# The depthwise convolution ahead of a linear recurrence: five vector operations, or five diagonal matrix products

## The chip, the cores and the metric

The program runs on the 8 cores of one Trainium2 chip, which form two dies of four cores. Each core has a matrix engine (TensorE, PE in the rows), a vector engine (VectorE, DVE), a scalar engine (ScalarE, ACT), GpSimd (POOL, which issues the weight loads here) and SyncE (SP, which issues the loads and stores of activations). Each engine runs its own instructions strictly in the order of the program and waits at semaphores for the others. The metric is the device time of the slowest core in microseconds.

## The reference, cut to what matters

One layer works on 16 short context sequences and 4 long latent sequences. Every position goes through a modulated norm and one input projection, whose columns are split into four parts, `xr`, `yr`, `u` and `v`. The part that matters here is `xr` (512 channels):

```python
xc = dw_conv(xr, p["lru_conv_w"], p["lru_conv_b"], LRU_CONV_LEFT)   # width 4, two taps to the left
hf = rglru_direction(xc, h0_fwd, ...)    # gates from xc, then a scan forward
hb = rglru_direction(xc, h0_bwd, ...)    # the same backward
o_lru = gelu(yr) * (hf + hb)
```

`dw_conv` computes `out[t] = b + sum_k w[k] * x[t + k - left]` with its own weights in each channel. Its result `xc` feeds the gates (two small matrix products per direction, then sigmoids, an exponential and a square root) and the scans. Everything else (a spatial gating branch, the output projection, the gated feed-forward block with its own width-3 convolution, the norms) is not touched by the change.

## The kernel before, in words

A core has two context sequences of 256 positions, handled together as one tile of 512 columns (the prompt), and one direction of half a latent sequence: of its 2048 positions it needs all four tiles of 512 for the states and finishes two of them. Channels lie on the 128 partitions, positions in the free dimension, so the 512 channels are four chunks, `c` = 0 to 3. Matrix products take bf16 weights from a ring of six slots (`wring`), which POOL refills as TensorE frees them.

`A` is an f32 buffer [128, 4, 2052] that holds `xr` with its padding. `conv_tile` makes one convolution: in each chunk one `tensor_scalar` (centre tap times weight, plus bias) and four `scalar_tensor_tensor` (the other taps; the reversed cores need a fifth tap, so all have five, one of them with weight zero), f32 from SBUF to SBUF into `S`, then a cast to bf16 into `H`. After each chunk it yields. It runs five times: once for the prompt, and for the latent tiles 3, 2, 0 and 1.

`lru_dir` makes one direction of one tile: for each of two halves (two chunks each) the gate products (`gw`), two tanh and one exponential on ScalarE and a square on VectorE; then the square roots; then per half the scans on VectorE.

The order of the work is the order in which the generators are advanced. The prompt runs straight through: projection of `xr`, `conv_tile`, modulation products (`csil` with `wada`), `lru_dir` forward, more modulation, `lru_dir` backward. Later `interleave` (line 272) advances the rest of the prompt (`phase_b2`) as the main generator and, four steps at each of its yields, `sample_front`: first the four chunks of the convolution of tile 3, then three rounds of `merge`, in each of which the steps of a direction of one tile alternate with the four chunks of the convolution of the next tile. Half 0's gates come first, then chunk 0, half 1's gates, chunk 1, the square roots, chunk 2, half 0's scans, chunk 3, half 1's scans. A round here means one of these three, and a step the convolution of one chunk; `out-proj` is the output projection of the prompt (8 products per output chunk), which runs between the rounds' steps.

PSUM results rotate through six banks (`bank`). Operations of all kinds are recorded by helpers: L218 is every matrix product, L226 every ScalarE activation, L229 every `scalar_tensor_tensor`, L233 every `tensor_tensor`, L239 every `tensor_scalar` with two operations, L436 the cast of the convolution, L486 and L490 the scans.

Of the kernel before, what the change touches and what calls it, by code (L numbers as in the profile page):

```python
# [9 lines left out]
ALU = mybir.AluOpType  # L10
# [116 lines left out]
def build_program():  # L127
    ws = _build(None)
    return _build(ws)


def _build(wsched):
    nc = bass.Bass("TRN2", target_bir_lowering=False)
    P = Prog()
# [3 lines left out]
    def dram(name, shape, kind="ExternalInput", dt=F32):  # L138
        return nc.dram_tensor(name, list(shape), dt, kind=kind).ap()
# [77 lines left out]
    def mm(out, lhsT, rhs, start, stop, reads, writes):  # L217
        P.op("pe", lambda e: e.matmul(out, lhsT=lhsT, rhs=rhs, start=start, stop=stop), reads, writes)  # L218

    def act(out, in_, func, reads, writes, bias=None, scale=None):  # L220
        kw = {}
        if bias is not None:
            kw["bias"] = bias
        if scale is not None:
            kw["scale"] = scale
        P.op("act", lambda e: e.activation(out=out, in_=in_, func=func, **kw), reads, writes)  # L226

    def stt(out, in0, scalar, in1, op0, op1, reads, writes):
        P.op("dve", lambda e: e.scalar_tensor_tensor(out=out, in0=in0, scalar=scalar, in1=in1, op0=op0, op1=op1),  # L229
             reads, writes)  # L230
# [54 lines left out]

    P.op("sp", lambda e: e.dma_start(out=pp[:], in_=pp_d), (), ["pp"], dma="const")
    P.op("sp", lambda e: e.dma_start(out=cvec[:], in_=cvec_d), (), ["cvec"], dma="const")
    P.op("sp", lambda e: e.dma_start(out=bsrow[:], in_=bsrow_d), (), ["bsrow"], dma="const")
    P.op("pool", lambda e: e.dma_start(out=gw[:].rearrange("p a b -> p (a b)"), in_=gw_d), (), ["gw"], dma="constb")
    P.op("pool", lambda e: e.dma_start(out=wsT[:].rearrange("p a b -> p (a b)"), in_=ws_d), (), ["wsT"], dma="constb")  # L290
    P.op("dve", lambda e: e.memset(ones_bf[:], 1.0), (), ["ones_bf"])
# [13 lines left out]

    _bb = bank()
    for g in range(4):
        mm(ps[:, _bb, g * 128:g * 128 + 128], ones_row[0:1, :], bsrow[0:1, g * 128:g * 128 + 128], True, True,
           ["ones_row", "bsrow"], [("ps", _bb)])
    act(bsbc[:].rearrange("p g q -> p (g q)"), ps[:, _bb, :], AF.Copy, [("ps", _bb)], ["bsbc"])  # L310


# [101 lines left out]
        xr_back(XT, rb, v, hslot, akeys, seqs)  # L414

    def conv_tile(akeys, segs, xc_slot, xset=0):
        two = len(segs) == 2
        if two:
            (_, ln0, ac0), (_, _, ac1) = segs
            pitch = ac1 - ac0  # L420
        for c in range(4):
            rk = ["pp", "Apad"] + [("A", c, t) for t in akeys]

            def src(tap):
                if two:
                    return A[:, c, ac0 - 2 + tap:ac0 - 2 + tap + 2 * pitch].rearrange("p (s l) -> p s l", l=pitch)[:, :, 0:ln0]
                (tc, ln, ac) = segs[0]
                return A[:, c, ac - 2 + tap:ac - 2 + tap + ln]

            dstv = S[:, xc_slot + c, :].rearrange("p (s l) -> p s l", l=ln0) if two else S[:, xc_slot + c, :]  # L430
# [436 lines left out]
```

How the kernel before makes its waits and increments, by code:

```python
            def body(e, mine=mine, ename=ename):  # L102
                waited = {}
                for o in mine:
                    tg = {}
                    for d in o.waits:
                        k, v = target(d)
                        if v > tg.get(k, 0):
                            tg[k] = v
                    for k, v in tg.items():
                        if waited.get(k, 0) < v:
                            e.wait_ge(sems[k], v)
                            waited[k] = v
                    ins = o.emit(e)
                    if o.signal:
                        key = ("dma", o.dma) if o.dma is not None else ("eng", o.eng)
                        ins.then_inc(sems[key], 16 if o.dma is not None else 1)
                if ename == "sp":
                    for k in final_wait_keys:
                        kk = ("dma", k)
                        if kk in totals:
                            e.wait_ge(sems[kk], totals[kk])
```

## Time and profile before

| | us |
|---|---|
| median of 2 runs (982.47 to 983.73) | 983.1 |
| the profiled execution | 983.7 |
| its span, slowest core (core 7) | 982.2 |
| spans of the eight cores | 972.6 to 982.2 |
| TensorE busy in the span | 670.5 |
| VectorE busy | 587.3 |
| ScalarE busy | 433.1 |
| granted TensorE clock, mean by core | 0.81 to 0.83 |

A share of 1.0 of the granted clock is 2.4 GHz, 0.5 is 1.2 GHz. Busy shares are means over stages that have different limits: the first 435 us (norms, the prompt, the convolutions and the scans) have a half idle TensorE, the rest is the feed-forward blocks, where TensorE is busy nearly throughout.

### The profile page before, as it was taken

To read this page: it belongs to the slowest core of one execution; us is meant where nothing else is said; L and a number is where in the kernel's file an instruction comes from. 1 tells how busy PE (TensorE), PEld (TensorE's weight loads), DVE (VectorE), ACT (ScalarE), POOL (GpSimd) and SP (SyncE) were. 2 spreads that over 40 slices of the span, in tenths; PEclk is the share of its full clock that TensorE was granted. 3 is DMA by queue.
4 is the path that set the end of the run, shared out by engine and by line. 5 is a ranking of instruction groups with operands and counts; after the bars stand their busy time and mean duration, and the time that the engine had idled before them with its cause. 6 is when DMAs were issued, how large, how long until landed. Compare 5 with 4: busy or idle time off the path is not lost.

```text
span 982.2 us, 10937 instructions; the slowest of 8 cores (972.6 to 982.2 us)
## 1 busy us (share of the span) xinstructions
PE 670.5 (68%) x3080; PEld 283.2 (29%) x3080; DVE 587.3 (60%) x872; ACT 433.1 (44%) x651; POOL 95.5 (10%) x184
## 2 busy tenths in 40 slices
PE   0262536568334232379998995799979957999793
PEld 0121211114101011024333452244434522444341
DVE  3058722228678898599994135599951344899612
ACT  1237444564553538834551153555420534655302
POOL 1110100000000000001111210011112100111110
PEclk9995656758656566579998996899999977999897
DMA  8699993224201011038875997499769974898582
GB/s 164 111 161 171 144 229 125 88 86 77 52 1 27 17 21 22 1 64 132 144 117 93 152 173 207 83 153 151 131 96 151 179 208 86 137 155 144 81 129 86
DMA packets 37852, 111.65 MB, mean 114 GB/s; under 512 B 3361, under 2 KB 3617, under 8 KB 37794
## 3 DMA queue, kind: packets, MB, share of 16 engines
q0 software_dynamic: 25920, 87.70, 55.5%
q1 hardware_dynamic: 11874, 23.26, 7.1%
q8 instruction: 27, 0.44, 0.2%
q14 instruction: 31, 0.25, 0.1%
HBM read 192.33 MB, written 6.30 MB: 202 GB/s over the span
## 4 chain that ended last, share of the span: by engine, by line
PE 42%; DVE 29%; issue 10%; ACT 8%; DMA 8%; DVEq 1%; ACTq 0%; SPq 0%
PE psum_all L218 42%; DVE sb_S L229 20%; DMA sb_S<-xs 4%; DMA sb_S<-xp 3%; ACT sb_H L226 3%; ACT sb_S L226 2%; DVE sb_S L233 2%; ACT psum_all L226 2%; DVE sb_A L490 1%; DVE sb_S L490 1%; DMA sb_wring<-wada 1%; DVE sb_H L229 1%; ACT L226 1%; DVEq L112 1%; DVE sb_A L486 1%
## 5 line engine op out<-in xcount | busy, mean ns | idle before, releaser
L218 PE MATMUL psum_all<-sb_H,sb_wring 128*128 128x512 bf16 x2272 | 563.9, 406 | 71.5 <-ACT sb_H L226 37.0
L218 PEld LDWEIGHTS psum_all<-sb_H,sb_wring 128*128 128x128 bf16 x2272 | 229.8, 102 | 402.7 <-issue 177.3
L229 DVE SCALAR_TENSOR_TENSOR sb_S<-psum_all,sb_pp,sb_S 128x504 f32<-128x504 f32 (+1 forms) x288 | 207.4, 740 | 23.1 <-ACT sb_S L226 7.7
L226 ACT ACTIVATE sb_H<-sb_S 128x512 bf16<-128x512 f32 x112 | 63.7, 622 | 234.9 <-PE psum_all L218 111.3
L218 PE MATMUL psum_all<-sb_H,sb_ones_bf 128*128 128x512 bf16 x112 | 46.0, 484 | 106.4 <-ACT sb_H L226 105.5
L226 ACT ACTIVATE sb_S<-psum_all,sb_pp 128x512 f32<-128x512 f32 x144 | 104.5, 768 | 12.4 <-PE psum_all L218 12.2
L229 DVE SCALAR_TENSOR_TENSOR sb_S<-psum_all,sb_modT,sb_S 128x512 f32<-128x512 f32 x48 | 35.8, 749 | 119.6 <-PE psum_all L218 115.9
L229 DVE SCALAR_TENSOR_TENSOR sb_S<-sb_S,sb_w,psum_all 128x512 f32<-128x512 f32 x64 | 45.2, 745 | 91.2 <-ACT sb_H L226 68.0
L226 ACT ACTIVATE sb_S<-sb_S 128x512 f32<-128x512 f32 x72 | 45.5, 632 | 120.4 <-DVE sb_S L229 120.4
L218 PE MATMUL psum_all<-sb_H,sb_gw 128*128 128x512 bf16 x64 | 27.2, 545 | 98.4 <-DVE sb_S L229 47.2
L253 POOL DMA_DIRECT2D sb_wring<-wup x72 | 38.0, 528 | 439.0 <-PE psum_all L218 439.0
L229 DVE SCALAR_TENSOR_TENSOR sb_S<-sb_A,sb_pp,sb_S 128x512 f32<-128x512 f32 x80 | 60.1, 751 | 8.4
L233 DVE TENSOR_TENSOR sb_H<-sb_S 128x512 bf16<-128x512 f32 x72 | 49.8, 692 | 9.0 <-ACT sb_S L226 1.5
L226 ACT ACTIVATE sb_H<-sb_S,sb_modT 128x512 bf16<-128x512 f32 x64 | 44.2, 725 | 24.4 <-DVE sb_S L229 24.4
L226 ACT ACT_TABLE_LOAD x33 | 42.3, 1283 | 27.0 <-DVE sb_S L229 12.0
L218 PEld LDWEIGHTS psum_all<-sb_H,sb_ones_bf 128*128 128x128 bf16 x112 | 11.3, 101 | 139.4 <-issue 134.8
L229 DVE SCALAR_TENSOR_TENSOR sb_S<-sb_S 128x512 f32<-128x512 f32 x64 | 43.7, 683 | 9.1 <-ACT sb_S L226 5.2
L226 ACT ACTIVATE sb_S<-sb_S,sb_lamh 128x512 f32<-128x512 f32 x32 | 26.1, 816 | 50.9 <-DVE sb_S L490 20.5
L229 DVE SCALAR_TENSOR_TENSOR sb_H<-sb_S,sb_pp,psum_all 128x512 bf16<-128x512 f32 x24 | 16.3, 742 | 42.4 <-ACT psum_all L226 42.4
L218 PEld LDWEIGHTS psum_all<-sb_H,sb_gw 128*128 128x128 bf16 x64 | 7.1, 112 | 115.0 <-issue 113.5
L253 POOL DMA_DIRECT2D sb_wring<-wdn x48 | 25.3, 528 | 141.9 <-PE psum_all L218 141.9
L233 DVE TENSOR_TENSOR sb_S<-sb_S 128x512 f32<-128x512 f32 x44 | 28.9, 686 | 14.7 <-ACT sb_S L226 13.4
(57 smaller groups left out, 340.0 us busy)
## 6 DMA issues: line engine op xcount, KB each, us to landing
sb_wring<-wup POOLq DMA_DIRECT2D x72, 512.0 KB, 6.2
sb_wring<-wdn POOLq DMA_DIRECT2D x48, 384.0 KB, 5.6
sb_wring<-wada POOLq DMA_DIRECT2D x24, 512.0 KB, 15.0
sb_S<-xs SPq DMA_DIRECT2D x6, 2048.0 KB, 9.6
sb_wring<-win POOLq DMA_DIRECT2D x22, 512.0 KB, 10.2
sb_wring<-wout POOLq DMA_DIRECT2D x12, 512.0 KB, 9.3
sb_S<-xp SPq DMA_DIRECT2D x2, 2048.0 KB, 21.9
ys<-sb_S SPq DMA_DIRECT2D x2, 2048.0 KB, 16.0
```

What stands on the lines that cost most here:

```text
L112: e.wait_ge(sems[k], v)
L218: P.op("pe", lambda e: e.matmul(out, lhsT=lhsT, rhs=rhs, start=start, stop=stop), reads, writes)
L226: P.op("act", lambda e: e.activation(out=out, in_=in_, func=func, **kw), reads, writes)
L229: P.op("dve", lambda e: e.scalar_tensor_tensor(out=out, in0=in0, scalar=scalar, in1=in1, op0=op0, op1=op1), reads, writes)
L233: P.op("dve", lambda e: e.tensor_tensor(out=out, in0=in0, in1=in1, op=op), reads, writes)
L253: P.op("pool", lambda e: e.dma_start(out=wring[:, s, 0:nel], in_=src_ap), (), [("w", s)], dma=("w", s))
L486: P.op("dve", lambda e, dst=dst, a_=AS_ + i, b_=TI_ + i, tc=tc, ln=ln, ini=ini: e.tensor_tensor_scan(out=dst[:, tc:tc + ln], data0=S[:, a_ ...
L490: P.op("dve", lambda e, dst=dst, a_=AS_ + i, b_=TI_ + i, tc=tc, ln=ln, ini=ini: e.tensor_tensor_scan(out=dst[:, tc:tc + ln][:, ::-1], data ...
```

## The change

The five vector operations of a step are replaced by five matrix products. A 128x128 identity is loaded once into `ident` (SP). In each chunk VectorE first multiplies it by the five columns of tap weights, which gives five diagonal f32 matrices in `dg`; TensorE multiplies each with the shifted f32 columns of `A` and accumulates the five in one PSUM bank (for the prompt's two sequences, two groups of five with 256 columns each); VectorE then adds the bias while it copies the bank to `S`, and casts as before. There is one `dg` for all chunks. To make room, the `bsrow` row moves into a part of `S`. The host code passes the identity; the input `bsrow` is the same.

```diff
+    ident = sb("ident", [128, 128])
+    dg = sb("dg", [128, 5, 128])
     ones_row = sb("ones_row", [1, 128])
-    bsrow = sb("bsrow", [1, 512])
...
-    P.op("sp", lambda e: e.dma_start(out=bsrow[:], in_=bsrow_d), (), ["bsrow"], dma="const")
+    P.op("sp", lambda e: e.dma_start(out=S[0:1, 16, :], in_=bsrow_d), (), [("S", 16)], dma="const")
+    P.op("sp", lambda e: e.dma_start(out=ident[:], in_=ident_d), (), ["ident"], dma="const")
...
     def conv_tile(akeys, segs, xc_slot, xset=0):
-        two = len(segs) == 2
...
         for c in range(4):
-            rk = ["pp", "Apad"] + [("A", c, t) for t in akeys]
...
-            ts(dstv, src(2), pcol("cw", 2 * 4 + c), pcol("cb", c), ALU.mult, ALU.add, rk, [("S", xc_slot + c)])
-            for tap in (0, 1, 3, 4):
-                stt(dstv, src(tap), pcol("cw", tap * 4 + c), dstv, ALU.mult, ALU.add, rk + [("S", xc_slot + c)],
-                    [("S", xc_slot + c)])
+            for tap in range(5):
+                ts(dg[:, tap, :], ident[:], pcol("cw", tap * 4 + c), None, ALU.mult, None, ["pp", "ident"], [("dg", tap)])
+            b = bank()
+            rk = ["Apad"] + [("A", c, t) for t in akeys]
+            for (tc, ln, ac) in segs:
+                for tap in range(5):
+                    mm(ps[:, b, tc:tc + ln], dg[:, tap, :], A[:, c, ac - 2 + tap:ac - 2 + tap + ln],
+                       tap == 0, tap == 4, [("dg", tap)] + rk, [("ps", b)])
             xb_ = XCB + 4 * xset + c
+            ts(S[:, xc_slot + c, :], ps[:, b, :], pcol("cb", c), None, ALU.add, None, [("ps", b), "pp"], [("S", xc_slot + c)])
             P.op("dve", lambda e, c=c, xb_=xb_: e.tensor_copy(out=H[:, xb_, :], in_=S[:, xc_slot + c, :]),
                  [("S", xc_slot + c)], [("H", xb_)])
             yield
```

On VectorE, two steps of tile 3's convolution stood like this before (the marks in brackets are the semaphores that a row waits for; s2 is VectorE's own):

```order
L239 TENSOR_SCALAR sb_S<-sb_A,sb_pp 128x512
L229 SCALAR_TENSOR_TENSOR sb_S<-sb_A,sb_pp,sb_S 128x512 [waits s2] x4
L436 CAST sb_H<-sb_S 128x512 [waits s2]
L239 TENSOR_SCALAR sb_S<-sb_A,sb_pp 128x512
L229 SCALAR_TENSOR_TENSOR sb_S<-sb_A,sb_pp,sb_S 128x512 [waits s2] x4
L436 CAST sb_H<-sb_S 128x512 [waits s2]
```

and stand like this now (s4 is TensorE's semaphore):

```order
L239 TENSOR_SCALAR sb_dg<-sb_ident,sb_pp 128x128 x5
L239 TENSOR_SCALAR sb_S<-psum_all,sb_pp 128x512 [waits s4]
L431 CAST sb_H<-sb_S 128x512 [waits s2]
L239 TENSOR_SCALAR sb_dg<-sb_ident,sb_pp 128x128 x5
L239 TENSOR_SCALAR sb_S<-psum_all,sb_pp 128x512 [waits s4]
L431 CAST sb_H<-sb_S 128x512 [waits s2]
```

The copy that waits for TensorE stands directly behind the five diagonals of its own chunk, and the next chunk's diagonals stand behind it.

On TensorE, the prompt's stage stood like this before, from the `xr` projection on:

```order
L218 MATMUL psum_all<-sb_H,sb_wring 128x512 x32
L218 MATMUL psum_all<-sb_csil,sb_wring 128x2 x64
L218 MATMUL psum_all<-sb_H,sb_gw 128x512 x8
L218 MATMUL psum_all<-sb_csil,sb_wring 128x2 x64
L218 MATMUL psum_all<-sb_H,sb_gw 128x512 x8
```

and now:

```order
L220 MATMUL psum_all<-sb_H,sb_wring 128x512 x32
L220 MATMUL psum_all<-sb_A,sb_dg 128x256 x40
L220 MATMUL psum_all<-sb_csil,sb_wring 128x2 x64
L220 MATMUL psum_all<-sb_H,sb_gw 128x512 x8
L220 MATMUL psum_all<-sb_csil,sb_wring 128x2 x64
L220 MATMUL psum_all<-sb_H,sb_gw 128x512 x8
```

All four chunks' convolutions stand between the whole projection and the first modulation and gate products.

Later on TensorE, from the latent tiles' and the prompt's `u` projections over the `v` projection (128x256) and the first round's gates to the spatial gating (`wsT`), before:

```order
L218 MATMUL psum_all<-sb_H,sb_wring 128x512 x96
L218 MATMUL psum_all<-sb_wring,sb_H 128x256 x64
L218 MATMUL psum_all<-sb_H,sb_gw 128x512 x8
L218 MATMUL psum_all<-sb_wsT,sb_H 128x128 x16
L218 MATMUL psum_all<-sb_H,sb_ones_bf 128x512 x4
```

and now:

```order
L220 MATMUL psum_all<-sb_H,sb_wring 128x512 x96
L220 MATMUL psum_all<-sb_A,sb_dg 128x512 x20
L220 MATMUL psum_all<-sb_wring,sb_H 128x256 x64
L220 MATMUL psum_all<-sb_H,sb_gw 128x512 x4
L220 MATMUL psum_all<-sb_A,sb_dg 128x512 x5
L220 MATMUL psum_all<-sb_H,sb_gw 128x512 x4
L220 MATMUL psum_all<-sb_A,sb_dg 128x512 x5
L220 MATMUL psum_all<-sb_wsT,sb_H 128x128 x16
```

Tile 3's four steps now stand ahead of the `v` projection, and half 1's gates stand behind chunk 0 of the round.

## Rows read from the trace of the kernel before

**Rows 1.** The page: busy time of three engines; the chain's shares by engine.

```profile
PE 670.5 (68%) x3080; PEld 283.2 (29%) x3080; DVE 587.3 (60%) x872; ACT 433.1 (44%) x651; POOL 95.5 (10%) x184
PE 42%; DVE 29%; issue 10%; ACT 8%; DMA 8%; DVEq 1%; ACTq 0%; SPq 0%
```

**Rows 2.** Busy time by stretch (start:end, length, engines with counts, granted clock, DMA).

```profile
63.00:82.00 19.00, 10.65 (x93) 4.86 (x91) 15.89 (x27) 9.82 (x17) 3.19 (x6) 0.79 1.04 171
...
250.00:366.00 116.00, 39.53 (x103) 12.26 (x102) 97.12 (x145) 51.93 (x72) 1.58 (x3) 0.57 0.13 23
```

**Rows 3.** The chain of waits: start, us, what; two of its pieces.

```profile
64.67 0.76 DVE sb_S L229
...
227.58 21.17 PE psum_all L218 x121
```

**Rows 4.** Groups of instructions by form: count | busy us, mean ns | idle before.

```profile
L239 DVE TENSOR_SCALAR sb_S<-sb_A,sb_pp 128x512 f32<-128x512 f32 x20 | 10.8, 540 | 2.6 <-ACT sb_A L226 2.6
...
L233 DVE TENSOR_TENSOR sb_S<-psum_all,sb_bsbc 128x512 f32<-128x512 f32 x12 | 8.2, 683 | 0.0
...
L237 DVE TENSOR_SCALAR sb_hba<-sb_pp 128x8 f32<-128x8 f32 x1 | 0.2, 165 | 0.0
```

**Rows 5.** Timeline, a cast with the gate products behind it, then a whole step.

```profile
304.84 0.43 DVE L436 CAST sb_H<-sb_S 128x512 bf16<-128x512 f32 x1
...
305.52 1.01 PE L218 MATMUL psum_all<-sb_H,sb_gw 128*128 128x512 bf16 x2 [4.89 <-DVE sb_H L436]
...
307.05 0.53 DVE L239 TENSOR_SCALAR sb_S<-sb_A,sb_pp 128x512 f32<-128x512 f32 x1
...
307.69 3.32 DVE L229 SCALAR_TENSOR_TENSOR sb_S<-sb_A,sb_pp,sb_S 128x512 f32<-128x512 f32 x4
...
311.11 0.43 DVE L436 CAST sb_H<-sb_S 128x512 bf16<-128x512 f32 x1
311.45 0.54 DVE L239 TENSOR_SCALAR sb_S<-sb_A,sb_pp 128x512 f32<-128x512 f32 x1
```

**Rows 6.** The only f32 products (`bsrow`): by tile (min/median/max ns), and three in time.

```profile
L218 PE MATMUL psum_all<-sb_bsrow,sb_ones_row x8: 416/416/547, 7.1 to 8.7; 1*128 1x128 f32 x8
...
7.62 0.84 PE L218 MATMUL psum_all<-sb_bsrow,sb_ones_row 1*128 1x128 f32 x3
```

**Rows 7.** Timeline of bf16 products: 128 columns; 512 columns in two stretches.

```profile
257.04 0.58 PE L218 MATMUL psum_all<-sb_wsT,sb_H 128*128 128x128 bf16 x4 [0.90 <-ACT sb_S L226]
...
346.51 3.62 PE L218 MATMUL psum_all<-sb_H,sb_wring 128*128 128x512 bf16 x8
...
505.23 3.61 PE L218 MATMUL psum_all<-sb_H,sb_wring 128*128 128x512 bf16 x16 [0.20 <-DVE sb_S L229]
```

**Rows 8.** Timeline of TensorE: two unbroken stretches from a pause, three restarts after idle time.

```profile
61.71 8.59 PE L218 MATMUL psum_all<-sb_H,sb_wring 128*128 128x512 bf16 x26 [0.49 <-ACT sb_H L226]
...
187.24 7.28 PE L218 MATMUL psum_all<-sb_H,sb_wring 128*128 128x512 bf16 x26 [0.49 <-ACT sb_H L226]
...
526.60 4.00 PE L218 MATMUL psum_all<-sb_H,sb_wring 128*128 128x512 bf16 x9 [3.44 <-DVE sb_H L233]
...
626.06 0.38 PE L218 MATMUL psum_all<-sb_H,sb_wring 128*128 128x512 bf16 x1 [3.35 <-ACT sb_H L226]
```

**Rows 9.** Timeline of the prompt's gates on ScalarE, and a later modulation group.

```profile
72.99 1.28 ACT L226 ACT_TABLE_LOAD   x1 [1.72 <-PE psum_all L218]
...
74.28 0.69 ACT L226 ACTIVATE sb_S<-psum_all,sb_hba 128x512 f32<-128x512 f32 x1
...
76.36 0.68 ACT L226 ACTIVATE sb_S<-psum_all,sb_hba 128x512 f32<-128x512 f32 x1
...
86.79 2.56 ACT L226 ACTIVATE sb_S<-sb_S,sb_pp 128x512 f32<-128x512 f32 x4
...
100.53 1.89 PE L218 MATMUL psum_all<-sb_csil,sb_wring 128*128 128x2 bf16 x64
```

**Rows 10.** Timeline of the `v` projection's start, and the last cast of tile 3's convolution.

```profile
241.58 7.15 PE L218 MATMUL psum_all<-sb_wring,sb_H 128*128 128x256 bf16 x64
...
243.82 0.43 DVE L436 CAST sb_H<-sb_S 128x512 bf16<-128x512 f32 x1
```

More of the change, by code:

```diff
@@ L145, in _build @@
     bsrow_d = dram("bsrow", [1, 512])
+    ident_d = dram("ident", [128, 128])
     gw_d = dram("gw", [128, 16 * 128])
@@ L307, in _build @@
     for g in range(4):
-        mm(ps[:, _bb, g * 128:g * 128 + 128], ones_row[0:1, :], bsrow[0:1, g * 128:g * 128 + 128], True, True,
-           ["ones_row", "bsrow"], [("ps", _bb)])
+        mm(ps[:, _bb, g * 128:g * 128 + 128], ones_row[0:1, :], S[0:1, 16, g * 128:g * 128 + 128], True, True,
+           ["ones_row", ("S", 16)], [("ps", _bb)])
     act(bsbc[:].rearrange("p g q -> p (g q)"), ps[:, _bb, :], AF.Copy, [("ps", _bb)], ["bsbc"])
@@ L416, in conv_tile @@
     def conv_tile(akeys, segs, xc_slot, xset=0):
-        two = len(segs) == 2
-        if two:
-            (_, ln0, ac0), (_, _, ac1) = segs
-            pitch = ac1 - ac0
         for c in range(4):
-            rk = ["pp", "Apad"] + [("A", c, t) for t in akeys]
[L424 to L430, printed above, removed]
-            ts(dstv, src(2), pcol("cw", 2 * 4 + c), pcol("cb", c), ALU.mult, ALU.add, rk, [("S", xc_slot + c)])
-            for tap in (0, 1, 3, 4):
-                stt(dstv, src(tap), pcol("cw", tap * 4 + c), dstv, ALU.mult, ALU.add, rk + [("S", xc_slot + c)],
-                    [("S", xc_slot + c)])
+            for tap in range(5):
[6 more added lines that the diff above has]
+                       tap == 0, tap == 4, [("dg", tap)] + rk, [("ps", b)])
             xb_ = XCB + 4 * xset + c
+            ts(S[:, xc_slot + c, :], ps[:, b, :], pcol("cb", c), None, ALU.add, None, [("ps", b), "pp"], [("S", xc_slot + c)])
             P.op("dve", lambda e, c=c, xb_=xb_: e.tensor_copy(out=H[:, xb_, :], in_=S[:, xc_slot + c, :]),
@@ L838 @@
             "xs": np.ascontiguousarray(xs.T), "xp": np.ascontiguousarray(xp.reshape(512, 1024).T),
-            "pp": pp, "cvec": cvec, "bsrow": np.ascontiguousarray(bs.reshape(1, 512)),
+            "pp": pp, "cvec": cvec, "ident": ident, "bsrow": np.ascontiguousarray(bs.reshape(1, 512)),
             "gw": gwm.reshape(128, 2048), "wsT": wsT,
```

## The prediction

> **What bounds the kernel now.** I read the page first [rows 1]. No engine is full over the span, and the chain of waits is TensorE for 42% of it and VectorE for 29%, so the question is which of the two ends last in the stages that hold the convolution. The stretches [rows 2] answer it. In the prompt's convolution, 63 to 82 us, VectorE is busy 15.89 of 19 us; in the latent one, 250 to 366 us, 97.12 of 116, while TensorE has 39.53 and a granted clock of 0.57. The chain [rows 3] runs through the prompt's convolution: all 16 `scalar_tensor_tensor` of it are pieces like the one at 64.67, and so are the 48 of the three rounds. One convolution is not on it: that of tile 3, whose four steps end on VectorE with the cast at 243.82 [rows 10] while the chain lies on TensorE for 21.17 us from 227.58, through the projections.
>
> So of 20 steps 16 are on the path and 4 are free. A step lasts 4.40 us, from the start of one centre tap at 307.05 to the next at 311.45 [rows 5]; on the path that makes 16 x 4.40 = 70 us. The change can win no more than this, and it begins to cost where TensorE was the one waited for.
>
> **The price of one new product.** Operands are f32 on both sides. The trace has only four such products, of 128 columns, and they leave eight records: two for each product. Three in a row take 0.84 us, one alone 0.416 [rows 6], so a record every 0.212 us and a product every 0.42. A bf16 product of 512 columns passes every 0.43 us at 1.2 GHz, since six more than the two of rows 5 take 3.62 - 1.01 us, and every 0.215 at 2.4 GHz, (3.61 - 0.38) / 15 [rows 5, 7, 8]. A quarter of 0.43 is 0.11 for 128 columns, and the four of 128 in 0.58 us agree [rows 7]. An f32 product therefore costs about four bf16 ones of its width. At 512 columns I take four times as well: 1.72 us at 1.2 GHz, 0.86 at 2.4; five taps 8.6 or 4.3. The ends: one pass (1.1 at 2.4 GHz, 2.15 at 1.2), if the f32 extra were a fixed cost that does not grow with columns; four passes, all at 1.2 GHz, 8.6. Four is nearest to the only f32 row.
>
> The Trainium skill says the same of longer products ("FP8 and Floating Point Precision", section TensorE Precision Notes): true f32 takes four passes through the array, for the pairs of high and low halves. By it the cheaper rivals below fall away and the sum stays; the rows at 128 columns agree, none here shows 512.
>
> **The clock.** Both levels occur. In an unbroken stretch that starts low the rise is seen in the pace: 26 products in 8.59 us are 25 x 0.215 + 0.38 plus 2.8 us, that is 13 products at the low level, 5.7 us; the 26 in 7.28 us give 7 products, 3.1 us [rows 8]. I take 4.4. After 3.35 us of idleness one product still has the short record of 0.38, after 3.44 in another place nine take 4.00 us, all low [rows 8]. The gaps between neighbouring steps will be shorter (2 us, below), so I let a step that follows a step directly run at 2.4 GHz (4.3 us), and one that follows a longer pause start low: 4.4 us there are 2.56 taps, the other 2.44 take 2.1, together 6.5 us.
>
> **What stands around the products in a step.** VectorE must finish the first diagonal: 0.165 us for 8 columns and 0.54 for 512 [rows 4], by a line through both 0.25 for 128. Then the signal to TensorE: 0.25 (cast over at 305.27, gate product at 305.52, [rows 5]); the last product's end, 0.38 - 0.215 = 0.17; the signal back, 0.25 again; the copy from PSUM with the bias, between 0.54 (`tensor_scalar` from SBUF) and 0.75, where I take 0.68 of the `tensor_tensor` that reads PSUM [rows 4]; 0.10 to the cast and 0.34 from its start to the next operation [rows 5]. Sum 2.04, call it 2.0; by the ends, 1.8 to 2.4. The other four diagonals run beside TensorE's first tap; if that cover went, they would add about 1 us.
>
> Nothing overlaps two steps: the copy stands directly behind its own diagonals on VectorE and waits for the last tap, and behind it stand the next diagonals, for which TensorE's next taps wait. A step is 4.3 + 2.0 = 6.3 us, or 8.5 from a low start, against 4.40.
>
> **Stage by stage.** *Prompt.* Before, the steps began beside the projection (the first tap of the chain is at 64.67, [rows 3]), and the gates of the first chunks ran beside the later steps: ScalarE began with them at 72.99 [rows 9]. Now all convolution products stand behind all of the projection, which ends at 61.71 + 8.59 = 70.3 [rows 8], and the gates behind the convolution. It goes 70.1 + 4 x 4.3 + 3 x 2.0 = 93.3; the 64 modulation products, 1.9, make 95.2; the first gate product 0.4; then ScalarE's table load 1.28, four chunks of 2.08 (74.28 to 76.36) and a table load again: 106.5, where the square roots begin. They began at 86.79 [rows 9]: **+19.7 us**, although VectorE's work got smaller. POOL's loads behind the moved `csil` wait with them; the stage behind shifts as a whole, so I add nothing.
>
> *Tile 3.* Its products stand between the `u` and the `v` projection on TensorE, whose path this is; TensorE waits there 4 x 4.3 + 3 x 2.0 = **+23.2 us** from 241.58 on [rows 10]. VectorE's relief is worth nothing, it was idle behind its four steps anyway.
>
> *Three rounds*, 12 steps. Chunk 0 follows the scans and chunk 3 a pair of scans, pauses of over 4 us, so I give these a low start; chunks 1 and 2 follow closer. 6 x 8.5 + 6 x 6.3 = 88.8, less 12 x 4.40 = 52.8: **+36**. Half 1's gates now stand behind chunk 0 on TensorE; ScalarE's work on them ran under the convolution before. From the last tap to the second square it is 0.8 + 0.69 + 0.75 + 2.08 + 0.69 = 5.0 us, where the copy, the cast and the squares alone need 2.7: +2.3 in each round, **+7**. Each round also has an out-proj group behind chunk 3's taps, 8 x 0.215 = 1.7, plus signals, against 1.1 of copy and cast: **+1** each, 3.
>
> SP's queue gets the identity's 64 KB ahead of the prompt's 2 MB tile, a 32nd of it; I cost that and the `bsrow` move at nothing, and it would be a 32nd of that tile's load.
>
> Sum: 19.7 + 23.2 + 36 + 7 + 3 = 89. The profiled execution took 983.7 us (span 982.2), 0.6 above the median of 983.1. 983.7 + 89 = **1073 us**, 9% slower.
>
> **Rivals.**
> - *The clock starts low in every step.* For it: the stretch from 250 to 366 us has 0.57 before, and the gate and out-proj products there run low. Against it: gaps of 2 us, shorter than the 3.35 that it outlived. All steps 8.5: prompt +28.5, tile 3 +32, rounds 12 x 4.1 + 10 = 59: 1103 us. Chance 0.22.
> - *It never rises.* f32 work counting for less is not excluded by any row. Steps 10.6: prompt 36.9, tile 3 40.4, rounds 74 + 10: 1145 us. Chance 0.10.
> - *Half the price* (two records, each streaming its columns once, 0.43 or 0.86 us a tap). Prompt 11, tile 3 14.6, rounds 10 + 10: 1029 us. Chance 0.09. Against it: the 0.212 us per record of 128 columns, twice what 128 columns need.
> - *One pass, so not slower:* the f32 extra at 128 columns would be a fixed cost. Five taps 1.1 or 2.15 us, steps 3.1 or 4.2: prompt +7, tile 3 +10, rounds 6 x -1.3 + 6 x -0.2 = -9, gates and out-proj still 7: 999 us, within 2%. It decides from a step below some 3.5 us on. Chance 0.05.
> - *The copy is never waited for,* so that VectorE has only 2 us of work a step: 16 x -2.4 = -39, 945 us. It would need taps of 0.1 us, below any row. Chance 0.02.
>
> **The numbers.** Main forecast 0.52 (with all steps at the high level it gives 1060, with the dearer copies and diagonals 1081). The range 1020 to 1125 holds it, the low starts and half the price, and leaves out the clock that never rises and the two cheapest cases, 0.17 in all. Beyond 2%, which is what a measurement here can tell from no change: faster 0.02, same 0.05, slower 0.93.
>
> **What would show it.** A diagonal product of 512 columns as two records, together 0.86 or 1.72 us apart from the next; VectorE idle some 4 to 6 us before each copy from PSUM, with TensorE as what ended it; the first square root of the prompt near 106 us; the `v` projection starting some 43 us later than 241.58 (20 from the prompt, 23 of its own); the granted clock of the rounds above 0.57. Wrong would be the forecast if the records are a quarter as long, if the rounds' clock stays at 0.5, or if VectorE is found copying without a wait.

## The result: 9.6% slower, and the profile after

The changed kernel takes **1076.8 us** (median of 12 runs), the kernel before 982.5 beside it (10 runs): ratio 1.0956, 95% interval 1.091 to 1.1003. The forecast was 1073 us, the range 1020 to 1125. In two of these 12 runs, and in one run each of e2, e4, e5, e8 and e11 below, one die ran at a lower clock; the ratios leave these runs out, and so do the times given for those five (with it e5 is 996.9 us, as later expectations have it).

The page of the changed kernel answers to [rows 1, 4]: span, busy times, the chain, and two groups of instructions (busy us, mean ns of one | idle us of the engine just before them, and what ended most of it). The helpers lie two lines further down than in the kernel before: L220 is every matrix product, L228 ScalarE's activations, L231 every `scalar_tensor_tensor`, L235 every `tensor_tensor`, and L239 now every `tensor_scalar` with one operation.

```profile
span 1073.7 us, 11458 instructions; the slowest of 8 cores (1066.7 to 1073.7 us)
PE 757.6 (71%) x3320; PEld 330.7 (31%) x3320; DVE 553.9 (52%) x892; ACT 432.3 (40%) x651; POOL 95.3 (9%) x184
PE 49%; DVE 23%; issue 10%; ACT 8%; DMA 8%; DVEq 1%; ACTq 0%; SPq 0%
L220 PE MATMUL psum_all<-sb_A,sb_dg 128*128 128x512 f32 (+1 forms) x240 | 111.1, 620 | 77.4 <-DVE sb_dg L239 77.4
L239 DVE TENSOR_SCALAR sb_S<-psum_all,sb_pp 128x512 f32<-128x512 f32 x20 | 15.0, 751 | 124.5 <-PE psum_all L220 124.5
```

VectorE has 33 us less work than before, and the kernel is 94 us longer. The last two rows show the exchange: TensorE sits idle for 77.4 us until a diagonal is written, VectorE for 124.5 us until the products are done. The two engines take turns.

Tile 3 is the cleanest place to read one step. TensorE's timeline of that stage (start, us, then the instruction, in brackets the idle time before it and what ended it):

```profile
260.72 4.46 PE L220 MATMUL psum_all<-sb_A,sb_dg 128*128 128x512 f32 x10
267.01 4.53 PE L220 MATMUL psum_all<-sb_A,sb_dg 128*128 128x512 f32 x10 [1.84 <-DVE sb_dg L239]
273.38 4.53 PE L220 MATMUL psum_all<-sb_A,sb_dg 128*128 128x512 f32 x10 [1.84 <-DVE sb_dg L239]
279.75 4.53 PE L220 MATMUL psum_all<-sb_A,sb_dg 128*128 128x512 f32 x10 [1.84 <-DVE sb_dg L239]
284.12 7.15 PE L220 MATMUL psum_all<-sb_wring,sb_H 128*128 128x256 bf16 x64
```

The same stretch on VectorE, from the first burst's end to the next diagonals:

```profile
265.29 0.75 DVE L239 TENSOR_SCALAR sb_S<-psum_all,sb_pp 128x512 f32<-128x512 f32 x1 [18.09 <-PE psum_all L220]
266.14 0.43 DVE L431 CAST sb_H<-sb_S 128x512 bf16<-128x512 f32 x1
266.48 1.06 DVE L239 TENSOR_SCALAR sb_dg<-sb_ident,sb_pp 128x128 f32<-128x128 f32 x5
```

Five products leave ten records, two each. From burst to burst it is 6.37 us: taps of 4.53 less 0.17 for the last one's end, plus 2.0 of copy, cast, first diagonal and signals. The `v` projection starts 23.4 us after the first burst; against 241.58 of [rows 10] it is 42.5 us late.

In the prompt (TensorE's and ScalarE's rows, the same layout) the gates and the square roots wait for the last chunk:

```profile
71.54 4.48 PE L220 MATMUL psum_all<-sb_A,sb_dg 128*128 128x256 f32 x20
78.27 6.24 PE L220 MATMUL psum_all<-sb_A,sb_dg 128*128 128x256 f32 x20 [2.25 <-DVE sb_dg L239]
86.35 4.56 PE L220 MATMUL psum_all<-sb_A,sb_dg 128*128 128x256 f32 x20 [1.84 <-DVE sb_dg L239]
92.75 4.56 PE L220 MATMUL psum_all<-sb_A,sb_dg 128*128 128x256 f32 x20 [1.84 <-DVE sb_dg L239]
...
99.61 1.28 ACT L228 ACT_TABLE_LOAD   x1 [26.95 <-PE psum_all L220]
110.58 2.56 ACT L228 ACTIVATE sb_S<-sb_S,sb_pp 128x512 f32<-128x512 f32 x4
```

The first square root comes at 110.58, before at 86.79 [rows 9]. ScalarE had been idle for 26.95 us. These are rows of two different cores, the slowest of each kernel; as the mean of the eight cores the first square root moves by 21.1 us (from 85.9 to 107.0).

The rounds' bursts are of both kinds. The four of the second round:

```profile
362.02 6.39 PE L220 MATMUL psum_all<-sb_A,sb_dg 128*128 128x512 f32 x10 [7.88 <-DVE sb_dg L239]
374.29 4.53 PE L220 MATMUL psum_all<-sb_A,sb_dg 128*128 128x512 f32 x10 [3.29 <-DVE sb_dg L239]
380.66 4.53 PE L220 MATMUL psum_all<-sb_A,sb_dg 128*128 128x512 f32 x10 [1.84 <-DVE sb_dg L239]
393.96 7.49 PE L220 MATMUL psum_all<-sb_A,sb_dg 128*128 128x512 f32 x10 [7.04 <-DVE sb_dg L239]
```

After a pause of 7 to 8 us a burst starts at the low level (1.2 GHz); after 3.29 and 1.84 these two do not. Of the twelve, three last 4.53 us and nine 5.96 to 7.53, together 73.2. By stretches (us, busy us and instructions of PE, PEld, DVE, ACT, POOL; then the granted clock, DMA share, GB/s) the stage of the rounds no longer keeps VectorE busy for 97.12 of 116 us as in [rows 2]:

```profile
300.00:366.00 66.00, 34.51 (x80) 14.03 (x79) 30.81 (x61) 18.27 (x25) 0.00 (x0) 0.73 0.00 0
366.00:430.00 64.00, 38.79 (x92) 15.66 (x90) 27.82 (x60) 21.11 (x29) 1.06 (x2) 0.84 0.10 17
```

No engine is half busy but TensorE, and that at 52% and 61%: a chain of hand-overs. The granted clock went up, from 0.57 to 0.73 and 0.84.

### The profile page after: what moved, and what is told of

Read it like the earlier page. It is cut to its first block, busy times and chain, and to the rows that moved or that the text cites. A ratio compares the mean times of both kernels' runs of the same rounds, so it can differ in the third digit from the quotient of the medians.

```text
span 1073.7 us, 11458 instructions; the slowest of 8 cores (1066.7 to 1073.7 us)
## 1 busy us (share of the span) xinstructions
PE 757.6 (71%) x3320; PEld 330.7 (31%) x3320; DVE 553.9 (52%) x892; ACT 432.3 (40%) x651; POOL 95.3 (9%) x184
## 4 chain that ended last, share of the span: by engine, by line
PE 49%; DVE 23%; issue 10%; ACT 8%; DMA 8%; DVEq 1%; ACTq 0%; SPq 0%
PE psum_all L220 49%; DVE sb_S L231 14%; ACT sb_H L228 4%; DMA sb_S<-xs 3%; DMA sb_S<-xp 3%; ACT sb_S L228 2%; DVE sb_S L235 2%; DMA sb_wring<-wada 2%; ACT psum_all L228 1%; DVE sb_A L485 1%; DVE sb_A L481 1%; DVE sb_S L485 1%; ACT L228 1%; DVE sb_H L231 1%; DVE sb_S L239 1%
## 5 line engine op out<-in xcount | busy, mean ns | idle before, releaser
L220 PE MATMUL psum_all<-sb_H,sb_wring 128*128 128x512 bf16 x2272 | 549.9, 399 | 69.8 <-ACT sb_H L228 34.9
L220 PEld LDWEIGHTS psum_all<-sb_H,sb_wring 128*128 128x128 bf16 x2272 | 225.9, 101 | 391.2 <-issue 158.5
L231 DVE SCALAR_TENSOR_TENSOR sb_S<-psum_all,sb_pp,sb_S 128x504 f32<-128x504 f32 (+1 forms) x288 | 207.4, 740 | 22.5 <-ACT sb_S L228 6.8
L220 PE MATMUL psum_all<-sb_A,sb_dg 128*128 128x512 f32 (+1 forms) x240 | 111.1, 620 | 77.4 <-DVE sb_dg L239 77.4
L228 ACT ACTIVATE sb_H<-sb_S 128x512 bf16<-128x512 f32 x112 | 63.7, 621 | 233.0 <-PE psum_all L220 109.9
L220 PE MATMUL psum_all<-sb_H,sb_ones_bf 128*128 128x512 bf16 x112 | 44.7, 468 | 96.3 <-ACT sb_H L228 94.5
L228 ACT ACTIVATE sb_S<-psum_all,sb_pp 128x512 f32<-128x512 f32 x144 | 104.3, 768 | 9.0 <-PE psum_all L220 8.7
L231 DVE SCALAR_TENSOR_TENSOR sb_S<-psum_all,sb_modT,sb_S 128x512 f32<-128x512 f32 x48 | 36.0, 750 | 119.3 <-PE psum_all L220 114.0
L228 ACT ACTIVATE sb_S<-sb_S 128x512 f32<-128x512 f32 x72 | 45.4, 631 | 123.0 <-DVE sb_S L231 123.0
L220 PEld LDWEIGHTS psum_all<-sb_A,sb_dg 128*128 128x128 f32 x240 | 52.3, 225 | 132.5 <-issue 129.8
L231 DVE SCALAR_TENSOR_TENSOR sb_S<-sb_S,sb_w,psum_all 128x512 f32<-128x512 f32 x64 | 45.0, 745 | 86.6 <-ACT sb_H L228 65.1
L239 DVE TENSOR_SCALAR sb_S<-psum_all,sb_pp 128x512 f32<-128x512 f32 x20 | 15.0, 751 | 124.5 <-PE psum_all L220 124.5
L235 DVE TENSOR_TENSOR sb_H<-sb_S 128x512 bf16<-128x512 f32 x72 | 49.8, 692 | 8.7 <-ACT sb_S L228 1.5
L228 ACT ACTIVATE sb_H<-sb_S,sb_modT 128x512 bf16<-128x512 f32 x64 | 44.1, 725 | 23.5 <-DVE sb_S L231 23.5
L220 PEld LDWEIGHTS psum_all<-sb_H,sb_ones_bf 128*128 128x128 bf16 x112 | 11.2, 100 | 128.2 <-issue 123.5
L231 DVE SCALAR_TENSOR_TENSOR sb_S<-sb_S 128x512 f32<-128x512 f32 x64 | 43.7, 683 | 9.9 <-ACT sb_S L228 5.3
L220 PE MATMUL psum_all<-sb_H,sb_gw 128*128 128x512 bf16 x64 | 20.8, 443 | 34.8 <-DVE sb_S L231 19.1
L235 DVE TENSOR_TENSOR sb_S<-sb_S 128x512 f32<-128x512 f32 x44 | 29.5, 688 | 28.6 <-ACT sb_S L228 27.4
L231 DVE SCALAR_TENSOR_TENSOR sb_H<-sb_S,sb_pp,psum_all 128x512 bf16<-128x512 f32 x24 | 16.3, 743 | 42.0 <-ACT psum_all L228 42.0
```

The source lines that it names most:

```text
L235: P.op("dve", lambda e: e.tensor_tensor(out=out, in0=in0, in1=in1, op=op), reads, writes)
```

## The experiments

Two theories at the start. *Price:* the four passes of an f32 product make the step long. *Turns:* each step is one unbroken chain from VectorE to TensorE and back, whatever a pass costs. First the stages were set apart and each suspect taken out alone. In all versions with bf16 diagonals the weights are rounded to bf16 and the products see only the upper 16 bits of `xr`, in the stages that run on TensorE.

**One pass (e1).** All 20 steps as in the change, with bf16 operands.

```diff
-    dg = sb("dg", [128, 5, 128])
+    dg = sb("dg", [128, 5, 128], BF16)
...
-   mm(..., dg[:, tap, :], A[:, c, ac - 2 + tap:ac - 2 + tap + ln], ...
+   mm(..., dg[:, tap, :], ahi(c, ac - 2 + tap, ln), ...   # the bf16 upper half of each f32
```

> Changed part of the computation: the diagonals are bf16 and the products read only the upper 16 bits of each f32 element of A (so xr cut to bf16), everything else, order and waits included, as in the change. Theory (the price is four passes of every tap, plus about 2 us of handing over in each step): five taps fall from 4.4 to 1.1 us at the high clock and from 8.6 to 2.15 at the low one. Prompt about -15, tile 3 -13, the twelve steps of the rounds -45 to -58, since their products lasted 73 us together: 990 to 1006 us, so still slower than before by 1 to 2%. Rival (the handing over and the order of the queues cost, the taps' length is secondary): above 1045 us. Rival (f32 or not is the same price per column): no change, 1077.

1010.3 us, ratio 1.0279 (1.025 to 1.0309). The passes are worth 66 us (the bursts got 70.5 us shorter, 111.1 to 40.6), and the kernel is still slower than before, and slower than expected. Its tile 3, on TensorE:

```profile
250.78 1.30 PE L220 MATMUL psum_all<-sb_A,sb_dg 128*128 128x512 bf16 x5
253.92 1.29 PE L220 MATMUL psum_all<-sb_A,sb_dg 128*128 128x512 bf16 x5 [1.84 <-DVE sb_dg L239]
257.05 2.29 PE L220 MATMUL psum_all<-sb_A,sb_dg 128*128 128x512 bf16 x5 [1.84 <-DVE sb_dg L239]
261.18 2.29 PE L220 MATMUL psum_all<-sb_A,sb_dg 128*128 128x512 bf16 x5 [1.84 <-DVE sb_dg L239]
263.27 9.07 PE L220 MATMUL psum_all<-sb_wring,sb_H 128*128 128x256 bf16 x64
```

The pauses are the same 1.84 us, but the bursts shrank from 4.5 to 1.3 us, and now the clock fell: the third burst takes 2.29 us and the `v` projection 9.07 instead of 7.15. On five of the eight cores it fell in the third burst, on two in the fourth, and the `v` projection took 7.54 to 9.07 us; on the eighth all four bursts took 1.3.

**Products a step ahead in the prompt and tile 3 (e2).** A second set of five f32 diagonals, and chunk c+1's products issued before chunk c's copy; the rounds unchanged.

```diff
         for c in range(4):
+            if c not in banks:
+                products(c)
+            if ahead and c < 3:
+                products(c + 1)       # diagonals into the other set, then the five products
```

> Same computation. In the prompt's convolution and in tile 3's, the next chunk's diagonals (a second set) and products are issued ahead of this chunk's copy, so TensorE need not wait for VectorE between chunks; the rounds stay as in the change. Theory: the pauses of TensorE between chunks go, 2.25 + 1.84 + 1.84 us in the prompt and 3 x 1.84 in tile 3, together -11 us: 1066 us; the taps' 4.4 us stay. Rival (the handing over is hidden or is not on the path of these two stages): 1077.

1061.3 us, ratio 1.0798 (1.0769 to 1.0826), 15 us better than the change, where 11 had been expected. In tile 3 TensorE does not wait any more (`sb_S` holds a part of the second set):

```profile
253.22 4.46 PE L221 MATMUL psum_all<-sb_A,sb_dg 128*128 128x512 f32 x10
257.51 3.60 PE L221 MATMUL psum_all<-sb_A,sb_S 128*128 128x512 f32 x8
...
270.39 7.15 PE L221 MATMUL psum_all<-sb_wring,sb_H 128*128 128x256 bf16 x64
```

17.2 us instead of 23.4: the three hand-overs of 2.0 are gone, the taps of 4.3 stay.

**The stages apart (e3, e4).** e3 puts the prompt's convolution back on VectorE, e4 the prompt's and tile 3's (`conv_dve` is the `conv_tile` of before).

```diff
-    drain(conv_tile([0, 1], pseg, XC))
+    drain(conv_dve([0, 1], pseg, XC))                         # e3 and e4
-            return conv_tile([max(t - 1, 0)...
+            f = conv_dve if t == 3 else conv_tile             # e4
+            return f([max(t - 1, 0)...
```

> Same computation, the prompt's convolution back on VectorE, tile 3's and the rounds' on TensorE. Theory (the prompt costs 20 us because its gates queue behind all its products on TensorE): 1054 to 1060 us. Rival (the loads behind it are the bound of that stage, so its delay is swallowed by then): above 1070.

> Same computation, the prompt's and tile 3's convolution back on VectorE, only the twelve steps of the rounds on TensorE. Theory: tile 3 costs its full 23 us on TensorE's path, so 23 less than the kernel with only the prompt's back: 1031 to 1037 us, and the rounds alone cost 46 to 54 us against before. Rival (tile 3's products only fill a pause): 1050 or more.

1057.0 us (ratio 1.0755, 1.0728 to 1.0782) and 1031.9 (1.0493, 1.0469 to 1.0516), both as expected. So of the loss the prompt has 20 us (1076.8 - 1057.0), tile 3 has 25, and the rounds 48 (1031.9 less 984.3 of the kernel before beside them). The traces agree for the rounds: from the start of the `v` projection to the start of the last scan, called the rounds' stage from here on, the kernel before takes 186.2 us (mean of the eight cores of the profiled execution, as in all figures of the stage) and e4 236.0.

**The rounds with one pass (e5).** e4 with e1's operands.

> Prompt's and tile 3's convolution on VectorE as before the change; the rounds' twelve steps on TensorE in one pass (bf16 diagonals, upper halves of A), in the change's order with its waits. Theory (a step is the handing over plus the taps, and the bursts are too short for the high clock): 1.9 + 2.3 = 4.2 us a step against 4.4 on VectorE, half 1's gates behind chunk 0 and out-proj behind chunk 3 still cost some 3 us a round: 986 to 994 us, within 2% of before. Rival (only the f32 passes cost, matrix products are otherwise free beside VectorE): 950 us or less.

995.0 us, ratio 1.0116 (1.0078 to 1.0155), a little above what was expected: 37 us of the rounds' 48 went with the passes (in the stage 41 of 50, at 195.3 us), for bursts that got 44 us shorter (71.3 to 27.0). And 12 steps with bursts of 2.3 us are still no cheaper than 4.40 us of vector work each.

**Everything that might help, at once (e6).** e5 with all 20 diagonals built once at the start, the next chunk's products issued a step ahead, two PSUM banks of their own (the others rotate through four meanwhile), and the cast on ScalarE.

```diff
+    for i in range(20):                       # once, at the start
+        ts(diag(i), ident[:], pcol("cw", i), None, ALU.mult, None, ["pp", "ident"], ["dgall"])
...
+            for j in (i, i + 1):
+                if j < 12 and j not in conv_ready:
+                    conv_ready[j] = conv_products(conv_seq[j][1], conv_seq[j][0])
...
-            P.op("dve", lambda e, ...: e.tensor_copy(out=H[:, xb_, :], in_=S[:, xc_slot + c, :]), ...
+            act(H[:, xb_, :], S[:, xc_slot + c, :], AF.Copy, ...
```

> As the run with the rounds in one pass, but all 20 diagonals are built once at the start (bf16), the products of the next chunk are issued a step ahead (two PSUM banks of their own), and the cast goes to ScalarE; VectorE keeps the copy with the bias. Theory (what the rounds lose is the handing over; without it VectorE, which ends last there, has 0.85 instead of 4.4 us a step, 12 x 3.55 = 43 us at most, of which ScalarE's gates, about as long as what is left, take some back): 945 to 965 us, faster than before. Rival (ScalarE's gates are the true bound of the rounds): 975 or more.

959.9 us, ratio 0.9754 (0.9733 to 0.9775): faster than both. Four edits at once do not say which one did it.

**A clock kept up by filler (e7).** e1 with eight unneeded products behind each of the first three bursts of tile 3.

```diff
+            for _ in range(fill if c < 3 else 0):             # fill = 8 in tile 3
+                mm(ps[:, 7, :], dg[:, 4, :], H[:, HK, :], True, True, ...)
```

> The one-pass kernel with, in tile 3's convolution, eight products of 512 columns whose result nobody reads behind each of the first three chunks, in the 1.84 us in which TensorE waits for VectorE. Theory (in the one-pass kernel the clock fell after two chunks because TensorE worked too little between, not because one pause was long): the clock stays high, the five taps of chunks 2 and 3 last 1.3 instead of 2.3 us and the v projection 7.15 instead of 9.07: 3 to 4 us less than the one-pass kernel, 1006 to 1007. Rival (the pauses alone decide, the clock falls again): the same or up to 3 us more.

1012.4 us, ratio 1.0283 (1.0257 to 1.031): no gain in the whole, against the 1006 to 1007 that were expected. In its place the filler did its work, on all eight cores:

```profile
252.36 1.30 PE L220 MATMUL psum_all<-sb_A,sb_dg 128*128 128x512 bf16 x5
253.50 1.89 PE L220 MATMUL psum_all<-sb_H,sb_dg 128*128 128x512 bf16 x8
...
261.79 1.29 PE L220 MATMUL psum_all<-sb_A,sb_dg 128*128 128x512 bf16 x5
262.92 7.15 PE L220 MATMUL psum_all<-sb_wring,sb_H 128*128 128x256 bf16 x64
```

From the first burst to the end of the `v` projection it is 17.7 us on every core, in e1 17.7 to 21.6, 19.9 on average. But in this profile tile 3 began 2.9 us later than in e1's (mean of the cores), before any filler ran. The 2.2 us are shown in this stage, in one execution of each kernel, and not in the median; what took them back stays open.

**Taking e6 apart (e8, e9, e10).** e8 is the kernel before with only the rounds' cast on ScalarE. e9 is e6 with the cast back on VectorE. e10 is e6 without the issue ahead (`for j in (i,)` for `for j in (i, i + 1)`).

> The kernel before with one edit: in the three rounds the bf16 cast of a chunk runs on ScalarE (12 casts), the convolution stays on VectorE. Theory: the gain of the version with products a step ahead comes from the convolution leaving VectorE, and the cast is worth its own 12 times 0.35 to 0.43 us on VectorE at most: 979 to 985 us against some 984. Rival: the cast on ScalarE alone explains that version: 960 to 965. Third: ScalarE is busy with gates when the cast is due, so the gate products start later: 985 to 995.

> The version that beat both kernels (one pass, products a step ahead, rounds only, 959.85 us) with the cast back on VectorE. Theory: the products issued ahead carry the gain, the cast adds its 12 times 0.35 to 0.43 us to VectorE: 962 to 966. Rival: the cast's place carries the gain: 980 or more. Third: the cast on ScalarE stood in the gates' way: 953 to 959.

> The same version with one edit: the five products of a chunk are issued in their own step instead of a step ahead; the 20 diagonals still built once, the cast on ScalarE, one pass. Theory: the order of issue carries much of the gain. From the version with serial steps (996.86) 12 steps times 5 diagonals of 0.25 us (15 us) and 12 casts of 0.35 to 0.43 (5 us) come off, which leaves 975 to 980. Rival: diagonals and cast were the whole of it and the issue ahead is worth nothing: 958 to 964.

e8: 991.1 us, ratio 1.0071 (1.0049 to 1.0094), slightly slower, as its third theory had it. e9: 951.8 (0.9668, 0.9643 to 0.9693), nearest to its third theory, so the cast on ScalarE cost e6 some 8 us. In e8 ScalarE waits for the chunk's vector operations to do the cast, half 1's gates stand behind it in ScalarE's order, and VectorE in turn waits for them with the squares:

```profile
305.74 0.63 ACT L226 ACTIVATE sb_H<-sb_S 128x512 bf16<-128x512 f32 x1 [5.86 <-DVE sb_S L229]
307.96 0.69 DVE L233 TENSOR_TENSOR sb_S<-sb_S 128x512 f32<-128x512 f32 x1 [2.31 <-ACT sb_S L226]
310.01 0.69 DVE L233 TENSOR_TENSOR sb_S<-sb_S 128x512 f32<-128x512 f32 x1 [1.36 <-ACT sb_S L226]
```

e10: 955.7 (0.971, 0.9686 to 0.9733), where 975 to 980 had been expected. My theory that the issue ahead carries the gain fell: without it the time is no worse. Left are the diagonals that stay, and the banks.

**Only the diagonals that stay (e11).** e5 with one edit; banks, cast and order of issue as in e5.

```diff
+    for i in range(20):                       # once, at the start
+        ts(diag(i), ident[:], pcol("cw", i), None, ALU.mult, None, ["pp", "ident"], ["dgall"])
...
-            for tap in range(5):
-                ts(dg[:, tap, :], ident[:], pcol("cw", tap * 4 + c), None, ALU.mult, None, ["pp", "ident"], [("dg", tap)])
...
-                    mm(..., dg[:, tap, :], ahi(c, ac - 2 + tap, ln), ..., [("dg", tap)] + rk, ...
+                    mm(..., diag(tap * 4 + c), ahi(c, ac - 2 + tap, ln), ..., ["dgall"] + rk, ...
```

> The version with one pass and serial steps in the rounds (996.86) with one edit: the 20 bf16 diagonals are built once at the start and stay, so no burst of products waits for VectorE to write its diagonals. Banks, cast and order of issue as there. Theory: the diagonals pinned every burst behind VectorE's queue, and TensorE runs ahead by itself once they stay; nearly the whole gap to 952 to 956 closes: 950 to 962. Rival: the two PSUM banks of their own carry it: 978 to 985, since only 12 times 5 builds of 0.25 us (15 us) come off.

**948.8 us, ratio 0.9663 (0.9639 to 0.9687)**, the lowest time, level with e9 within the noise, and 46 us under e5 (4.5 points by the ratios). The rounds' stage fell from 195.3 to 150.7 us. The 60 builds were 12.7 us of VectorE work; the rest are waits. The grouped rows of the rounds' products and of the copy, first e5:

```profile
L220 PE MATMUL psum_all<-sb_A,sb_dg 128*128 128x512 bf16 x60 | 27.0, 609 | 61.3 <-DVE sb_dg L239 61.3
L239 DVE TENSOR_SCALAR sb_S<-psum_all,sb_pp 128x512 f32<-128x512 f32 x12 | 9.0, 751 | 21.2 <-PE psum_all L220 21.2
```

and e11 (eight of its 20 diagonals lie in `sb_S`):

```profile
L220 PE MATMUL psum_all<-sb_A,sb_dg 128*128 128x512 bf16 x36 | 13.8, 505 | 21.0 <-DVE sb_S L239 14.4 <-DVE sb_S L231 5.5 <-ACT sb_S L228 1.1
L220 PE MATMUL psum_all<-sb_A,sb_S 128*128 128x512 bf16 x24 | 10.4, 523 | 0.0
L239 DVE TENSOR_SCALAR sb_S<-psum_all,sb_pp 128x512 f32<-128x512 f32 x12 | 8.9, 744 | 0.4 <-PE psum_all L220 0.4
```

VectorE waited 21.2 us for the products and now 0.4, with the same products in the same order. In the stage of the profiled core this accounts for nearly all of the gain: of 44.9 us, 12.7 are the builds, 20.8 these waits, and 9.8 other waits of VectorE that got shorter (for the gates, at the squares, 18.4 to 12.7 us; for the out-proj products 4.8 to 0.7). A burst that needs nothing from VectorE's queue runs while VectorE is in its scans, and its result lies ready when the copy's turn comes. One burst in e11's timeline, and on VectorE a scan and then the copy of this burst's result, which does not wait:

```profile
280.70 1.44 PE L220 MATMUL psum_all<-sb_A,sb_dg 128*128 128x512 bf16 x3 [6.86 <-DVE sb_S L239]
281.94 1.05 PE L220 MATMUL psum_all<-sb_A,sb_S 128*128 128x512 bf16 x2
...
286.42 1.28 DVE L516 TENSOR_TENSOR_SCAN sb_S<-sb_S,sb_pp 128x512 f32<-128x512 f32 x1
...
289.13 0.74 DVE L239 TENSOR_SCALAR sb_S<-psum_all,sb_pp 128x512 f32<-128x512 f32 x1
```

**The work of four passes, without the turns (e12).** e9 with each burst issued four times over into the same bank, the last one counting.

```diff
+        for rep in range(4):
             for tap in range(5):
                 mm(ps[:, b, :], diag(tap * 4 + c), ahi(c, t * T + tap, T), tap == 0, tap == 4, rk, [("ps", b)])
```

> The fastest version (951.84: resident diagonals, one pass, cast on VectorE, rounds only) with each burst of five products issued four times over into the same bank, the last one counting: TensorE's work of the four passes, without the waits for diagonals. It adds 15 products per step, 3.2 us at 0.215 us and 6.4 at 0.427, 39 to 77 us over twelve steps. Theory: with nothing to wait for, TensorE does most of this beside VectorE's and ScalarE's work: 952 to 975. Rival: the passes lie on the path in the rounds whatever the diagonals do: 985 to 1030.

958.5 us, ratio 0.9757 (0.9735 to 0.978): 6.6 us more than e9 by the medians, 9 by the ratios, 10 in the rounds' stage (153.1 to 163.4), for 180 products more, which in the profiles are 48 us of TensorE (23.5 to 71.9). Between e5 and e4 44 us of products cost 37 by the medians and 41 in the stage. The rows of the products and of the copy, first e4:

```profile
L220 PE MATMUL psum_all<-sb_A,sb_dg 128*128 128x512 f32 x120 | 71.3, 753 | 65.5 <-DVE sb_dg L239 65.5
L239 DVE TENSOR_SCALAR sb_S<-psum_all,sb_pp 128x512 f32<-128x512 f32 x12 | 9.0, 751 | 65.5 <-PE psum_all L220 65.5
```

and e12:

```profile
L220 PE MATMUL psum_all<-sb_A,sb_dg 128*128 128x512 bf16 x144 | 41.7, 398 | 0.2 <-DVE sb_S L239 0.2
L220 PE MATMUL psum_all<-sb_A,sb_S 128*128 128x512 bf16 x96 | 30.2, 396 | 0.0
L239 DVE TENSOR_SCALAR sb_S<-psum_all,sb_pp 128x512 f32<-128x512 f32 x12 | 8.9, 744 | 1.6 <-PE psum_all L220 1.6
```

TensorE's work on the rounds' convolution is equally long in both (71.3 and 71.9 us), and the kernels are 73 us apart; they differ in the operands, the banks and the order of issue as well, not only in the diagonals that stay. In e12 TensorE works beside the scans (its rows and VectorE's, mixed):

```profile
302.07 0.84 PE L220 MATMUL psum_all<-sb_A,sb_dg 128*128 128x512 bf16 x3
...
302.75 0.62 PE L220 MATMUL psum_all<-sb_A,sb_S 128*128 128x512 bf16 x2
302.92 1.28 DVE L534 TENSOR_TENSOR_SCAN sb_S<-sb_S,sb_carry 128x512 f32<-128x512 f32 x1
303.20 0.84 PE L220 MATMUL psum_all<-sb_A,sb_dg 128*128 128x512 bf16 x3
```

So both theories hold, but not as a sum: a pass costs most of what it lasts as long as the engines take turns, and about a fifth or less once they don't. What e12 still pays shows in VectorE's waits for the gates (19.4 us, in e9 12.3) and for the out-proj products (5.0, in e9 1.9), which stand behind the bursts on TensorE. Not run are f32 diagonals that stay (twenty of them would need 10 KB on each partition, four times the change's set), so how much of the changed kernel's own loss they would give back is not shown; nor are diagonals that stay in the prompt and in tile 3, which e4 to e6 and e8 to e12 leave on VectorE.

## Why the prediction was right, step by step

- **16 of 20 steps on the path, 4 free.** Right. Tile 3, whose vector steps had been free, lost in full, and relief of VectorE was worth nothing there (25 us between e3 and e4).
- **An f32 product is four bf16 ones.** Right: five taps of 512 columns take 4.53 us, or 4.36 from start to next start, 0.87 a product against 0.215. The Trainium skill ("FP8 and Floating Point Precision", section TensorE Precision Notes) says four passes; the trace, which before had only 128 columns [rows 6], now agrees at 512. Half price and one pass are out.
- **The hand-over of 2.0 us.** Right: 6.37 - 4.36 = 2.01. Inside it the copy was too cheap: 0.75 us, not 0.68, the upper end that had been named; the other parts together came out 0.1 lower. The idle time of VectorE before a copy, 4 to 6 us by the forecast, is 4.1 in tile 3 behind its first step and 4.0 to 7.1 in the rounds.
- **Prompt +19.7.** 20 us by e3. The first square root comes at 107.0 us as the mean of the eight cores, where 106.5 had been worked out (at 110.58 in the slowest core, whose projection starts 1.2 us later than in the core of [rows 9]). Against before, that mean moves by 21.1 us. Where TensorE comes to tile 3, 18.9 are left: the `v` projection began at 237.9 before, the first burst at 256.8 now. So the stage behind did not quite shift as a whole, as the prediction had it, and that 20 came out is in part luck.
- **Tile 3 +23.2.** 23.4 in the trace, 25 by e3 and e4; `v` 42.5 us later where 43 was said.
- **Rounds +46 (36, 7 and 3).** 48 by e4. Right in the sum, by two misses that partly cancel, so again with some luck. In e4 the twelve bursts are 71.3 us, less 12 x 0.17 for their ends 69.3, where the forecast had 6 x 6.5 + 6 x 4.3 = 64.8. A low burst is as long as forecast (the nine in the profile of the change 6.62 on average, less 0.17), but there are nine of them, not six: chunks 1 and 2 of the first round and chunk 1 of the third, which "follow closer" in the prediction, came after pauses of 4.35, 5.88 and 4.71 us. The rest (hand-over, gates, out-proj) is then 47.7 + 52.8 - 69.3 = 31.2 us instead of 34; its three parts were not measured singly.
- **The clock.** I let a step after a pause of 2 us run high because a pause of 3.35 us had been outlived [rows 8]. In the rounds this rule came out on every core: bursts after 3.29, 1.84 and 1.73 us ran high, those after 4.34 us and more did not. In the prompt it failed: after 2.25 us chunk 1 took 6.24 us instead of 4.56, on five of the eight cores, while on the other three it took 4.56 after the same pause. In e1, pauses of 1.84 us let the clock fall when the bursts between them were 1.3 us instead of 4.5. In the changed kernel this cost 1.7 us in one step. In e1 eleven of the rounds' twelve bursts were not high throughout (26.0 us in all), which is part of why it took 1010 us where the rival "one pass", with six high, had 999.
- **Rivals.** "Low start in every step" (1103) is refuted by tile 3, where all four bursts ran high on all cores; "never rises" by the same rows. "The copy is never waited for" had been given 945 us and the condition of taps of 0.1 us. The time is close to e11's (948.8 us, copies waiting 0.4 us in the rounds), but by chance: the rival counted 16 steps, e11 has 12 on TensorE. And the condition was wrong: e11's taps are 0.2 to 0.4 us. What it takes is that a burst can start before VectorE comes to its step.
- **What the sum did not say.** "Nothing overlaps two steps" was written as a fact of the step, and the diagonals were priced at 0.25 us each. e11 shows that this fact was the price in the rounds with one pass: five diagonals, rewritten by VectorE in every step, tie each burst to VectorE's queue, and 46 us hang on it there. The Trainium skill ("Perfetto Trace Analysis", section Optimization Strategy) takes the same gap repeating on the engine that should be saturated as a possible sign that there is no room for the next tile, buffer count among the causes. The 1.84 us before the bursts of tile 3 are such a gap, and it is gone in e2, which has a second set and also issues the next products ahead; no run adds buffers alone.

## What to carry to other kernels

Moving work from a full engine to a half idle one gains only what no longer passes through the full engine's queue: ask of each new instruction whether its operands are written there, in the step, and, if it is to be issued ahead, whether they have a buffer of their own as in e2. Constants, such as diagonals of weights, belong outside the loop; here, in the rounds with one pass, that alone turned 1.2% slower into 3.4% faster. Price an engine's added work by what stands beside it, not by its length: some 45 us of added products cost 7 to 10 us when they could run ahead and 37 to 41 when they had to wait.

## What the runs showed of the hardware that was not expected

- The clock does not go by the pause alone. With pauses of 1.84 us it stayed at 2.4 GHz between f32 bursts of 4.5 us, on all eight cores, and fell to 1.2 between bf16 bursts of 1.3 us, on seven cores of eight; with eight more products (1.9 us) in the pause it stayed up on all eight. And in the prompt one pause of 2.24 or 2.25 us was followed by a burst of 6.2 us on five cores and of 4.56 on three, while in the second round 3.29 us was followed by a high burst on all eight.
- VectorE's `tensor_scalar` on 512 f32 columns takes 0.75 us from PSUM, with one operation, and 0.54 from SBUF, with two [rows 4], so the copy that replaces five instructions is dearer than the first of them.
- The weight loads of f32 diagonals leave 240 records for 120 products, of 0.23 us on average; those of bf16 diagonals leave one for each product, of 0.11 to 0.13 us on average (e11, e5).
